# Four 32-column strips of TensorE for the token scalars and the q and k norm sums, parameters fetched from ScalarE's queue, and a reordered lift, gather and final scatter in a decoder layer

**Profile.** How to read it: one execution, slowest core, us unless ns; L and a number is a source line. 1 busy time by engine, 2 the same in 40 slices (tenths; PEclk the granted TensorE clock), 3 DMA queues, 4 the chain that set the end, 5 groups by cost and what they waited for, 6 DMA issues and landing times.

```text
span 1207.2 us, 13340 instructions
## 1 busy us (share of the span) xinstructions
PE 1146.9 (95%) x5617; PEld 586.5 (49%) x5617; DVE 307.8 (25%) x731; ACT 127.9 (11%) x217; POOL 16.5 (1%) x43
## 2 busy tenths in 40 slices
PE   9999999999999999998989898999999889889986
PEld 8788888855434344343434343434434343435332
DVE  3579641445302121120202020211202020202021
ACT  3641111001000000000000000000000000000011
POOL 1110100000000000000000000000000000000000
PEclk9999999999999999999999999999999999999999
DMA  9854843649999999999999999999999999999994
GB/s 260 267 168 133 293 129 115 252 200 360 408 427 426 429 428 425 429 428 425 428 429 426 428 428 428 427 428 426 429 428 426 428 428 427 428 428 428 426 424 183
DMA packets 63628, 444.66 MB, mean 368 GB/s; under 512 B 8668, under 2 KB 33488, under 8 KB 37968
## 3 DMA queue, kind: packets, MB, share of 16 engines
q1 hardware_dynamic: 57968, 438.38, 88.3%
q0 software_dynamic: 1184, 3.43, 1.0%
q10 hardware_dynamic: 4416, 1.99, 0.7%
HBM read 442.31 MB, written 1.46 MB: 368 GB/s over the span
## 4 chain that ended last, share of the span: by engine, by line
PE 57%; DMA 33%; DVE 5%; issue 2%; SPq 2%; ACT 1%; POOL 1%; ACTq 0%; DVEq 0%
DMA ring<-in_w_down 31%; PE bank L894 22%; PE bank L954 14%; PE bank L572 7%; PE bank L807 2%; PE bank L861 2%; PE bank L993 2%; SPq L446 1%; PE bank L777 1%; PE bank L766 1%; DVE hn L1350 1%; DVE ring L1347 1%; PE bank L886 1%; DVE cvm L1233 1%; DMA base_out_copy<-hn 1%
## 5 line engine op out<-in xcount | busy, mean ns | idle before, releaser
L894 PE MATMUL bank<-ring,cvg 128*64 128x512 f32 x2048 | 448.5, 593 | 9.4 <-DMA ring<-in_w_gate_up 9.0
L894 PEld LDWEIGHTS bank<-ring,cvg 128*64 128x64 f32 x2048 | 147.3, 137 | 290.3 <-issue 264.1
L954 PE MATMUL bank<-ring,cvg 128*64 128x512 f32 x1024 | 234.4, 613 | 30.8 <-DMA ring<-in_w_down 30.8
L1612 DVE TENSOR_SCALAR cvm<-bank 128x512 f32<-128x512 f32 x33 | 22.8, 691 | 638.8 <-PE bank L894 638.8
L572 PE MATMUL bank<-ring 128*128 128x256 f32 x768 | 171.0, 382 | 0.0
L954 PEld LDWEIGHTS bank<-ring,cvg 128*64 128x64 f32 x1024 | 79.9, 141 | 183.2 <-issue 183.2
L572 PEld LDWEIGHTS bank<-ring 128*128 128x128 f32 x768 | 145.7, 192 | 20.1 <-issue 0.4
L2008 ACT ACTIVATE cvm<-cvm 128x512 f32<-128x512 f32 x33 | 20.8, 629 | 499.7 <-DVE cvm L1612 499.7
L861 PEld LDWEIGHTS bank<-ltm,hn 128*128 128x128 f32 x480 | 58.8, 196 | 6.6 <-issue 6.6
L861 PE MATMUL bank<-ltm,hn 128*128 128x128 f32 x480 | 59.0, 281 | 0.0
L993 PE MATMUL bank<-vb,ltm 128*128 128x512 f32 x128 | 57.7, 593 | 0.0
(11 more groups left out here) (347 smaller groups left out, 552.5 us busy)
## 6 DMA issues: line engine op xcount, KB each, us to landing
ring<-in_w_gate_up SPq DMA_DIRECT2D x128, 2048.0 KB, 33.0
ring<-in_w_down SPq DMA_DIRECT2D x58, 2048.0 KB, 35.7
ring<-in_w_in SPq DMA_DIRECT2D x24, 1024.0 KB, 7.0
ring<-in_w_down SPq DMA_DIRECT2D x12, 1024.0 KB, 33.8
ring<-in_w_out SPq DMA_DIRECT2D x4, 1024.0 KB, 4.9
ring<-in_w_up_ml SPq DMA_DIRECT2D x2, 1024.0 KB, 5.0
ring<-in_w_up_gdn SPq DMA_DIRECT2D x2, 1024.0 KB, 5.1
xs<-in_x SPq DMA_DIRECT2D x2, 512.0 KB, 4.5
```

The source lines that it names most:

```text
L894: mm = pe.matmul(B[4 + half][side * SLOTS:(side + 1) * SLOTS, :], rows, w[:, (k % 2) * PIECE + at:(k % 2) * PIECE + at + HALF], start=Fals ...
L954: mm = pe.matmul(B[6 + half][e * SLOTS:(e + 1) * SLOTS, :], actT[:, e, at:at + SLOTS], by_block(double(of[e]), 4)[:, j, half * HALF:(half ...
L1612: dve.tensor_scalar(g2, both[:, :, :, 0], SWIGLU_LIMIT, None, ALU.min).then_inc(sem("glu_g_ready"), 1)
```

**Timings so far.**

| | before |
|---|---|
| median of 3 timed runs (lowest to highest) | 1210.34 us (1208.82 to 1211.38) |
| profiled execution's own time | 1209.04 us |
| span of the trace | 1207.2 us |
| mean granted TensorE clock | 0.988 of full speed |
| TensorE busy, whole span | 1146.9 us |
| DMA, 285 to 1181 us | mean 426 GB/s |
| DMA, 260 to 270 us | 2 GB/s |
| TensorE's wait at 149.6 us for the solved blocks (DMA) | 0.3 us |

**Task.**

```python
h = rms_norm(x, norm_mix)
proj = h @ w_in          # 16 of its columns are the tokens' scalars: g_a, g_b, m_i, m_f for 4 heads
a_q = l2_normalize(silu(conv(g_q))) * 128 ** -0.5      # 4 heads of 128
a_k = l2_normalize(silu(conv(g_k)))
o_a = gated_delta_rule(a_q, a_k, a_v, log_decay, beta) # solves a triangular system
o_b = mlstm_chunkwise(b_q, b_k, b_v, i_pre, logf)
y = sigmoid(gate_gdn) * (norm_a(o_a) @ w_up_gdn) + sigmoid(gate_ml) * (norm_b(o_b) @ w_up_ml)
x = x + y @ w_out
h = rms_norm(x, norm_ffn)
logits = h @ w_router + b_router                       # top 4 of 32 experts
x = x + sum_e gate_e * (swiglu(h @ w_gate_up[e]) @ w_down[e])   # 32 experts, 12.6 MB of weights each
out = rms_norm(x, norm_final)
```

**Change tried.**

- The product for the 16 token scalars has its operands exchanged: the weights `wsc`, padded to 32 columns, are held, and `hT` (256 columns) moves. Eight partial products go to four 32-row strips of a bank; VectorE copies them out, and two small products with `fold` add the strips, four matmuls into the first projection.
- The sums for the q and k norms: each head's product goes to its own strip of 32 rows, with a block of ones, in place of four accumulated products with `select`. Square root and reciprocal now run over 128 rows.
- The four transfers of `prm` are issued by ScalarE, ahead of those of `wsc`, and no longer by SyncE, ahead of w_in. The second tile's normalised input is written by ScalarE.
- Columns of the lifts are put between recurrence products, and the first lift waits for its two banks one by one.
- The gather for group 1 moves from ahead of `gate_up(0, 1)` to inside it.
- The last scatter follows the last down product and is split by tile, each tile followed by the lone expert's scatter; the lone expert's result has a buffer of its own (`y_lone`). The final norm goes tile by tile. Two semaphores fewer and some renamed.

The diff, without the renamed semaphores and the loop for left-over items:

```diff
@@ -187,13 +187,15 @@
         base_in = base_out[:, 1]
         mv_s = mixer_only(T * H * (DH + 1)).rearrange("p (t h c) -> p t h c", t=T, h=H)
         base_step = mixer_only(BASE * BASE // 4)[0:NB * H * T, :]
-        norms = vb[0:H, 0:2, :, :].rearrange("p n t i -> p n (t i)")
+        norms = vb[:, 0:2, :, :].rearrange("p n t i -> p n (t i)")
         norm_copy = nc.dram_tensor("norm_copy", [2, H, S], F32).ap()
-        select = sb("select", [P, 2 * H - 1])
+        fold = mixer_only(4 * H)
+        scal_parts = vb[:, 3, :, :].rearrange("p t i -> p (t i)")
         spread_norms = [late[6], late[3]]
         base_in_copy = nc.dram_tensor("base_in_copy", [NB, H * T, BASE, BASE], F32).ap()
         base_out_copy = nc.dram_tensor("base_out_copy", [NB, H * T, 2, BASE, BASE], F32).ap()
-        wsc = mixer_only(KC * 4 * H).rearrange("p (k c) -> p k c", k=KC)
+        STRIP = 32
+        wsc = vb[:, 2, :, :].rearrange("p t i -> p (t i)").rearrange("p (k c) -> p k c", c=STRIP)
         sbias = sb("sbias", [P, 4 * H])
         alog = sb("alog", [P, H])
         gnorm = sb("gnorm", [P, DH])
@@ -287,6 +289,7 @@
         onehot_lone = ltm[:, 3, :, 0:SLOTS]
         xT_lone = cvm[:, 2 * HC - 2:2 * HC, :].rearrange("p a (b s) -> p (a b) s", s=SLOTS)
         actT_left = act[:, 1, :]
+        y_lone = cvm[:, 0:4, :].rearrange("p a s -> p (a s)")
         ysb = vb[:, :, :, :].rearrange("p h t i -> p (h t i)")
 
         bdn = ysb[0:E, :]
@@ -380,12 +383,6 @@
             for t in range(T):
                 sp.dma_start(xs[:, t, :], x.rearrange("b (t p) d -> p (b t) d", p=P)[:, t, :]).then_inc(sem(f"x{t}_loaded"), 16)
 
-            at = 0
-            for src, name in ((gdn_conv, "l w (c p) -> (l w c) p"), (ml_conv, "l w (c p) -> (l w c) p"),
-                              (norm_mix, "l (c p) -> (l c) p"), (norm_ffn, "l (c p) -> (l c) p")):
-                v = src.rearrange(name, p=P)
-                sp.dma_start(prm[at:at + v.shape[0], :], v).then_inc(sem("prm_loaded"), 16)
-                at += v.shape[0]
             for dst, src in ((sbias[:, 0:H], gdn_dt_bias), (sbias[:, 2 * H:3 * H], ml_b_i), (sbias[:, 3 * H:4 * H], ml_b_f),
                             (alog[:, :], gdn_a_log)):
                 sp.dma_start(dst, src.rearrange("l c -> (l c)").partition_broadcast(P)).then_inc(sem("sbias_loaded"), 16)
@@ -517,7 +514,7 @@
 
             def keep_norms(n):
                 pool.wait_ge(sem("rows_ready"), n + 2)
-                pool.dma_start(norm_copy[n], norms[:, n, :]).then_inc(sem("norms_kept"), 16)
+                pool.dma_start(norm_copy[n], norms[0:P:STRIP, n, :]).then_inc(sem("norms_kept"), 16)
 
             def spread_norm(n):
                 pool.wait_ge(sem("norms_kept"), 16 * (n + 1))
@@ -554,7 +551,7 @@
 
         @block.tensor
         def _(pe):
-            def proj(j):
+            def proj(j, after_four=None):
 
                 dst = B[6 + j % 2]
                 landed(pe, j)
@@ -565,6 +562,8 @@
                 w = slot3(j % RING, KC)
                 for c in range(2):
                     for k in range(KC):
+                        if after_four is not None and (c, k) == (0, 4):
+                            after_four()
                         if NAT_FIRST <= j < GATE_FIRST:
                             lhs, rhs = hT[:, k, c * P:(c + 1) * P], w[:, k, :]
                         else:
@@ -610,13 +609,23 @@
                 transposes([hn[:, t, k * P:(k + 1) * P] for k in range(KC)], [2 * t, 2 * t + 1], "h_turned")
 
             pe.wait_ge(sem("scal_loaded"), 32)
-            for t in range(T):
-                pe.wait_ge(sem("hT_ready"), 2 * t + 2)
-                for k in range(KC):
-                    mm = pe.matmul(B[5][:, t * 4 * H:(t + 1) * 4 * H], hT[:, k, t * P:(t + 1) * P], wsc[:, k, :],
-                                   start=(k == 0), stop=(k == KC - 1))
+            pe.wait_ge(sem("hT_ready"), 2 * T - 1)
+            for k in range(KC):
+                if k == KC // 2:
+                    pe.wait_ge(sem("hT_ready"), 2 * T)
+                mm = pe.matmul(B[5][k % 4 * STRIP:(k % 4 + 1) * STRIP, 0:S], wsc[:, k, :], hT[:, k, :], start=(k < 4),
+                               stop=(k >= 4), skip_group_check=True)
             mm.then_inc(sem("scal_done"), 1)
-            proj(0)
+
+            def fold_scal():
+
+                pe.wait_ge(sem("scal_taken"), 1)
+                for t in range(T):
+                    mm = pe.matmul(B[5][:, t * 4 * H:(t + 1) * 4 * H], scal_parts[:, t * P:(t + 1) * P], fold[:, :],
+                                   start=True, stop=True)
+                mm.then_inc(sem("scal_done"), 1)
+
+            proj(0, fold_scal)
             proj(1)
 
             pe.wait_ge(sem("masks_ready"), 2)
@@ -640,8 +649,8 @@
 
             def norm_sums(n):
                 for h in range(H):
-                    mm = pe.matmul(B[2][0:H, n * S:(n + 1) * S], select[:, H - 1 - h:2 * H - 1 - h], attn[:, h, :, :],
-                                   start=(h == 0), stop=(h == H - 1))
+                    mm = pe.matmul(B[2][h * STRIP:(h + 1) * STRIP, n * S:(n + 1) * S], ones[:, 0:STRIP], attn[:, h, :, :],
+                                   start=True, stop=True, skip_group_check=True)
                 mm.then_inc(sem("norm_sums"), 1)
 
             pe.wait_ge(sem("squares_ready"), 1)
@@ -755,23 +764,23 @@
 
                 j = UP_FIRST + i
                 landed(pe, j)
-                if i == 0:
-                    pe.wait_ge(sem("proj_taken"), N_IN - CONV_PIECES)
                 if i >= 1:
                     pe.wait_ge(sem("lift_taken"), i)
                 src = cvm[:, 0:HC, :]
                 w = slot3(j % RING, HC)
                 for c in range(4):
+                    if i == 0 and c % 2 == 0:
+                        pe.wait_ge(sem("proj_taken"), N_IN - CONV_PIECES - 1 + c // 2)
                     for k in range(HC):
                         mm = pe.matmul(B[6 + c // 2][:, (c % 2) * S:(c % 2 + 1) * S], w[:, k, c * P:(c + 1) * P],
                                        src[:, k, :], start=(k == 0), stop=(k == HC - 1))
                 mm.then_inc(sem("piece_done"), 1)
 
-            def lift_chunk(i, t, banks):
+            def lift_chunk(i, t, banks, columns=range(4)):
 
                 landed(pe, UP_FIRST + 2 + i)
                 w = slot3((UP_FIRST + 2 + i) % RING, HC)
-                for c in range(4):
+                for c in columns:
                     for k in range(HC):
                         at = (c % 2) * S + t * P
                         mm = pe.matmul(B[banks[c // 2]][:, at:at + P], w[:, k, c * P:(c + 1) * P],
@@ -790,14 +799,16 @@
             lift(1)
             pe.wait_ge(sem("rhs1_ready"), 1)
             chunk_products(0, "u1_done", lambda h: (invT[:, h, 1, :], ub[:, h, :]))
+            pe.wait_ge(sem("ogT_ready"), 1)
+            lift_chunk(1, 0, (4, 5), (0,))
             pe.wait_ge(sem("u1_ready"), 1)
             chunk_products(2, "au_done", lambda h: (attn[:, h, 1, :], ua[:, h, :]))
-            pe.wait_ge(sem("ogT_ready"), 1)
-            lift_chunk(1, 0, (4, 5))
+            lift_chunk(1, 0, (4, 5), (1, 2, 3))
             pe.wait_ge(sem("lift_taken"), 2)
-            lift_chunk(0, 0, (6, 7))
+            lift_chunk(0, 0, (6, 7), (0, 1, 2))
             pe.wait_ge(sem("og_ready"), T)
             transposes([og[:, 1, h * P:(h + 1) * P] for h in range(H)], (2,), "og_turned")
+            lift_chunk(0, 0, (6, 7), (3,))
             pe.wait_ge(sem("ogT_ready"), T)
             lift_chunk(0, 1, (6, 7))
             lift_chunk(1, 1, (4, 5))
@@ -932,6 +943,9 @@
                         mm.then_inc(sem("shared_first_done"), 1)
                     if n == 0 and e == 0 and i == 0:
                         count_items()
+                    if n == 0 and e == 1 and i in (1, 2):
+                        pe.wait_ge(sem("onehot_ready"), 4 * T)
+                        gather(1, 2 - i)
                     if n == N_GROUPS - 1 and e == 0 and i == 1:
                         gather_lone()
 
@@ -984,15 +998,14 @@
                     mm = pe.transpose(B[to][:, t * P:(t + 1) * P], weighted[:, t, :], ident[:, :])
                 mm.then_inc(sem("weighted_turned"), 1)
 
-            def scatter(n):
+            def scatter(n, tiles=range(T)):
 
                 pe.wait_ge(sem("y_copied"), n * 2 + 2)
                 pe.wait_ge(sem("scat_ready"), n + 1)
-                for t in range(T):
+                for t in tiles:
                     for half in range(2):
-                        mm = pe.matmul(B[2 * t + half], scat[:, t, :], ysb[:, half * HALF:(half + 1) * HALF],
-                                       start=False, stop=False, skip_group_check=True)
-                mm.then_inc(sem("scattered"), 1)
+                        pe.matmul(B[2 * t + half], scat[:, t, :], ysb[:, half * HALF:(half + 1) * HALF],
+                                  start=False, stop=False, skip_group_check=True)
 
             def seed_sums():
 
```

(59 more changed lines are left out.)

**Predicted.** TensorE was taken to set the pace up to 54 us and from 150 to 278 us, then the weights' stream at 426 GB/s, then the tail. Savings 3.1 + 2.1 + 1.3 = 6.5 us, less 0.5, gave 1204.2 us, range 1201.0 to 1208.0.

**Outcome.** About level: a run takes 0.4% less time than it did.

| | before | after |
|---|---|---|
| median of 20 timed runs (lowest to highest) | 1211.31 us (1208.28 to 1215.99) | 1206.10 us (1203.65 to 1210.80) |
| ratio to before, 95% interval | | 0.996 (0.995 to 0.997) |
| profiled execution, its own time | 1209.04 us | 1207.01 us |
| span of the trace | 1207.2 us | 1205.3 us |
| first expert's first product starts | 285.70 us | 285.68 us |

The kernel became 0.4% faster. The two traces differ by less (1.9 us of span) than the two medians (5.2 us): single executions of either kernel lie up to 7 us apart. Their first experts even start at the same time. In this pair, what the changed kernel gains in the lifts it has lost ahead of them: its product behind the solved blocks starts at 152.38 us for 149.59 us.

A forecast was written before the change was run, and what follows sets the result against it.

The forecast's parts named there:

- front: Up to 54 us, at TensorE's pace: 1.8 us from the scalars' product and 1.3 us from the first norm sum, 3.1 us.
- middle: From 150 to 278 us: three TensorE waits of 0.8 us each get other matmuls put into them, counted as 2.1 us.
- tail: Behind the last weight transfer: first tile's final norm done ahead and the scatter filling the copy gap save 1.3 us.
- the token scalars: Before the first projections: 3.72 us becomes about 1 us in overlapping strips, plus about 0.5 us fold; 1.8 us saved.
- the norm sums: q and k norms: first sum's 1.89 us falls to a quarter, saving 1.3 us; second counted as nothing, transfers pacing the chain.
- the 0.5 us for ScalarE: Deducted from the summed savings for work that ScalarE now does later: 0.5 us.
- the moved gather: In the expert part: moving it releases a weight place earlier, worth 0.2 us at most.
- The stream follows TensorE: From 286 us: expert weights stream once TensorE is done with the mixer, so mixer savings should move the whole stream.
- a way to the other side: Serial strips, parameters' transfers delaying scalars' weights and the stream not starting earlier would eat all but the end's gain: 1211 us.
- The clock in the first projections: First two projections, clock of 0.5: denser strips removing it save 1.6 us more; a growing dip loses as much.

**Why the prediction was right, and where one of its terms was wrong.**

The prediction summed a front of 3.1 us, a middle of 2.1 us and a tail of 1.3 us, took off 0.5 us, and gave 1204.2 us for 1210.34, a saving of 6.1 us. Measured were 1206.10 us against 1211.31 us; by the ratio of 0.996 (0.995 to 0.997) the saving is 3.6 to 6.1 us. The direction and the order of size held. Of the four gains in the sum, those of the middle and the tail held, that of the token scalars had the right sign and a size that stays open, and that of the norm sums had the wrong sign.

Part of the closeness is luck. The front was counted as 3.1 us, 2.6 us once the 0.5 us for ScalarE are taken off; put alone, its two parts measured 2.8 us saved and 2.3 us lost, 0.5 us in sum. That the forecast still held rests on a range 7 us wide and on single parts that are known to 1.5 us only. Of the 1.9 us between 1204.2 and 1206.10 us, 1.0 us is the start: three runs of the kernel before gave 1210.34 us, twenty gave 1211.31 us.

**The main cause of the gain.** The kernel is 0.4% faster because TensorE is sooner done with the work ahead of the expert weights' stream, by the token scalars and the lifts, and because the tail behind the stream is shorter. Three parts, each put alone on the kernel before, had a ratio below 1: the strips for the token scalars with the transfers moved (ratio 0.9977, 0.9964 to 0.9989), the reordered lifts with the moved gather (0.9984, 0.9972 to 0.9996) and the tail by tiles (0.9990, 0.9980 to 1.0001, and 1.6 us in the trace). The fourth, the strips for the norm sums, cost time: 1.0019 (1.0007 to 1.0032). As points these are 2.8, 1.9 and 1.2 us saved and 2.3 us lost, 3.6 us in sum, each with about 1.5 us either way; the whole measured 4.8 us by its ratio. Which of the three is the largest is not shown, and the tail's gain is clear of noise only in the trace.

**The stream follows TensorE, as said.** The expert weights stream from the end of the mixer on, and the prediction had all that the mixer saves move the end. From the first expert's product to the start of the last group's second down product the traces show 896.1 us before, 895.8 us in the changed kernel, 897.3 us with the lifts and the gather alone, and 897.9 us in a kernel whose first expert started at 295.25 us for 285.70, because nine small transfers, issued later, had held up ScalarE. Over all eight kernels the first expert starts between 281.7 and 295.3 us, and this stretch lies between 895.8 and 897.9 us. So what is saved ahead of the stream moves its end, to within 2 us in a single trace.

**The middle: right, and a little small.** The prediction counted 2.1 us for three waits of 0.8 us. With the lifts and the gather changed alone all three are gone, and the stretch from the solved blocks of the triangular system to the output product takes 92.7 us for 95.6. The time fell by 0.5 to 3.4 us. For the moved gather it allowed 0.2 us at most; the stream was no shorter, so nothing of it is shown.

**The tail: right.** Counted were 1.3 us, from the second norm write queueing 1.4 us behind the first and from the gap while the lone expert's result is copied. With the tail by tiles alone, and in the whole change, it takes 23.8 us from the last group's second down product to the end, for 25.4 us.

**The scalars: the right sign, the size open.** The prediction took 3.72 us down to about 1 us, added 0.5 us for the fold and counted 1.8 us. The strips' product takes 1.07 us at full clock and the fold's matmuls about 0.5 us. A delay of the scalars' weights it named only as a way to the other side, and put nothing for it in the sum. It came: the parameters' four transfers now go ahead of the weights in ScalarE's queue, so these are issued at 2.8 us for 1.0 us and take 7.1 to 7.5 us to land for 5.9 us (medians of two transfers). They land at 11.9 to 12.4 us in all four traces that have the strips, and TensorE waits 1.3 to 1.9 us for them, where the old product began at 10.7 to 11.6 us. Against that, the first projection starts at 13.0 to 14.2 us in those four, and at 14.2 to 15.4 us in the four with the old product; the third projection starts at 30.5 us in the mean of those four for 31.3 us in the others. The traces so give 0.8 us, the timed runs 1.3 to 4.4 us. Which it is stays open; 1.8 us is in between. Moving 1.7 MB of other small transfers out of the way left the weights landing at 12.4 us, so those do not delay them. That the queue's order does was not tried by itself.

**ScalarE's later work: mostly hidden.** ScalarE begins its work on the gates at 17.9 us in the changed kernel and at 19.4 and 20.0 us in two others with the strips, for 16.8 us before. As a wait this showed only once: 1.1 us ahead of the third projection, in the one execution whose first projections ran at full clock. There TensorE waited for the first convolution on VectorE, which had waited for ScalarE. With the scalars' part alone the third projection (30.06 us) starts just behind that convolution's end (29.92 us), so a front much earlier than this would meet the same limit.

**The clock in the first projections: neither better nor worse.** The prediction kept 1.6 us open either way, should the denser strips remove or lengthen the stretch at 0.50 (1.2 GHz). It began between 8 and 16 us with the old product and between 10 and 16 us with the new one, and in one execution of a kernel with the strips it did not come at all. It varies from run to run and is no effect of the change that the traces could show.

**The norm sums: the term that failed.** The prediction counted 1.3 us saved by the first sum, since TensorE sets the pace up to 54 us, and nothing for the second. The matmuls did what was said, 0.64 us for 1.89 us twice. With these strips alone on the kernel before, the median rose from 1211.42 to 1213.10 us (1.0019, 1.0007 to 1.0032). The steps, in the traces of that kernel and of the kernel before, are these:

1. TensorE is done 2.1 us sooner with the sixth projection, while VectorE's reciprocal of the second norm starts only 0.9 us sooner. SyncE sends for the next 1 MB of w_in at 61.07 us for 63.20 us.
2. That transfer runs beside the second norm's trip through DRAM, on which k's normalisation waits. The trip takes 12.5 us for 9.4 us (9.4 to 10.6 us in the four kernels with the old sums). About 1 us of the growth is in the write, 2.1 us in the read.
3. TensorE, which had no wait here, idles 2.96 us. After it the granted clock is 0.50 until past 76 us: the k product takes 3.78 us for 1.95 us and the projection behind it 8.30 us for 7.07 us, together 3.1 us. In the changed kernel the same wait of 2.98 us cost 1.6 us behind it.

Step 2 was isolated: with the whole change, and that one piece of w_in held until the norms were back, the read takes 5.0 us for 7.0, the trip 10.4 us for 12.5, and TensorE's wait is 0.85 us for 3.0; the ratio is 0.9940 (0.9918 to 0.9961), which overlaps with the change's own 0.995 to 0.997. Why the write is longer with the strips stays open. The first sum's 1.3 us were there at first: with the piece held, the second reciprocal starts 26.1 us behind the third projection for 27.4 us before. But the trip, still 1.0 us longer than before, takes most of it, and to the product behind the solved blocks it is 119.0 us from the third projection in both kernels. The prediction had called the second sum worthless because the chain behind 54 us is paced by transfers, which is true; it did not ask what TensorE, being early there, would send for.

**What to carry to other kernels.**

When an engine off the critical path is made faster, look at what its earlier signals release. Here 1.25 us saved twice let a 1 MB fetch start 2.1 us earlier, beside a smaller transfer (512 KB) that the chain waits for, and the saving became a wait of 3 us and a halved clock behind it. A bulk fetch with slack (held until 66 us, this one was not needed before 102 us) can be made to wait for the smaller transfer with one semaphore wait. Where many terms are each near the noise of the timed runs, put each alone on the kernel before: a sum that comes out right can hold a term of the wrong sign.

**What the runs showed of the hardware.**

Four products of 128x256 with 32 columns held each, in four strips, take 0.64 us where four accumulated ones of 128x256, with 4 columns held each, take 1.89 us, a factor of 2.95. The Trainium skill, page "TensorEngine Tiling (Array Packing)", section "Theoretical Speedup", gives up to 4 times for a dimension of 32 or less; the trace agrees with it as a bound.

A wait of 2.96 us in the midst of dense matmuls cost more than itself: 3.1 us more at a granted clock of 0.50 after it. A wait of 2.98 us in the same place, in another kernel, cost 1.6 us more. A wait of 0.85 us in the same place left the clock at 1.00 and the k product at 2.05 us.
